# RWKV pairs written out, block transposes on VectorE, the sample chunk beside the first, a fused state step

### What does this kernel compute?

```python
def _wkv_step(S, inp):
    r, w, k, v, a, b = inp
    sa = jnp.einsum('bhvk,bhk->bhv', S, a)
    S = S * w[:, :, None, :] + sa[..., None] * b[:, :, None, :] + v[..., None] * k[:, :, None, :]
    return S, jnp.einsum('bhvk,bhk->bhv', S, r)
...
    gates = jax.nn.sigmoid(zg).reshape(B, T, N_BRANCH, D_MODEL)
    mixed = (gates[:, :, 0] * (o_a @ lw['p_a']) + gates[:, :, 1] * (o_b @ lw['p_b'])
             + gates[:, :, 2] * (o_m @ lw['p_m']))
```

### What does the change do?

The loop over the pairs is written out in the program on all five engines, with waits against constants and without `settle`. The turning of `vb`, `bh`, `kh`, of the input state and of the two final states goes from TensorE (with a copy by ScalarE or VectorE) to VectorE: `turn` is one transpose of all 32x32 blocks and four that write the blocks off the diagonal to the other side. The second copy of the inverse is a block transpose of the first on VectorE, at the start and after levels 0 to 3; L980 and L1007 go. `rw_gram` is raised by the last Gram matmul instead of after a drain. The sample chunk is worked in the first round beside chunk 0, so that there are four rounds (`ROUNDS`); chunk 0 has no state product. The value part of the state's change is issued ahead of U, the value part of W1 ahead of the state, and the next state is one operation on VectorE with the decay folded into `se` and a scaled state kept in `S1`. Of the 32 merge quarters, five instead of four stand ahead of the Gram products, eight instead of ten in the rounds, and one behind the rounds.

```diff
+
+        ROUNDS = ((0, NCH - 1), (1,), (2,), (3,))
+        NR = len(ROUNDS)
...
-            with sp.Fori(1, PAIRS) as j:
+            for j in range(1, PAIRS):
                 for q in range(4):
-                    sp.wait_ge(s("mg_mm"), 10 * j + (MG_LAST[q] - 10))
-                    settle(sp)
-                    for d_, s_ in merge_strips(j, q)(q):
-                        sp.dma_start(d_, s_).then_inc(full[q], 16)
+                    strip(R_PAIR + 4 * j + q, merge_strips(j, q))
...
-            with pe.Fori(0, PAIRS) as j:
...
-                merge_mms(4)
+                merge_mms(5)
 
                 pe.wait_ge(s("rw_hat"), j + 1)
-                settle(pe)
...
-                        mm(b2[hs, o2:o2 + P], kh[hs, cs], ra, start=True, stop=True)
-                        mm(bank[5][hs, CH * c:CH * c + CH], RA[hs, c, 0, :], bh[hs, cs], start=True, stop=True)
-
-                for f in range(3 * NCH):
-                    m_, c = divmod(f, NCH)
-                    for hs in halfs:
-                        mm(bank[6 + f // 8][hs, CH * (f % 8):CH * (f % 8) + CH], (vb, bh, kh)[m_][hs, CH * c:CH * c + CH],
-                           id64[hs, :], start=True, stop=True)
-                pe.drain()
-                pe.sem_inc(s("rw_gram"), 1)
+                        ins = mm(b2[hs, o2:o2 + P], kh[hs, cs], ra, start=True, stop=True)
+                ins.then_inc(s("rw_gram"), 1)
                 merge_mms(2)
...
                 pe.wait_ge(s("rw_T"), j + 1)
-                settle(pe)
...
                     pe.wait_ge(s("rw_lvPm"), 5 * j + l + 1)
-                    settle(pe)
                     for c in range(NCH):
                         for hs in halfs:
-                            if l < 4:
-                                mm(bank[3][hs, CH * c:CH * c + CH], TT[hs, 1, c, :], PM[hs, c, :], start=True, stop=True)
                             ins = mm(bank[4][hs, CH * c:CH * c + CH], PM[hs, c, :], TT[hs, 1, c, :], start=True, stop=True)
                     ins.then_inc(s("rw_lvTT"), 1)
                     merge_mms(1)
                 pe.wait_ge(s("rw_lvT"), 5 * j + 5)
-                settle(pe)
-
...
-                pe.wait_ge(s("rw_tok"), j + 1)
-                settle(pe)
-                for hs in halfs:
-                    mm(bank[7][hs, 0:CH], SIst[hs, :], id64[hs, :], start=True, stop=True)
-                pe.drain()
-                pe.sem_inc(s("rw_sini"), 1)
-                for c in range(NCH):
-                    S0 = S0s[:, c % 2, :]
-                    cs = slice(CH * c, CH * c + CH)
-                    pe.wait_ge(s("rw_s0"), NCH * j + c + 1)
-                    settle(pe)
-                    for hs in halfs:
-                        mm(bank[2][hs, 0:CH], RA[hs, c, 0, :], S0[hs, :], start=True, stop=False)
-                        ins = mm(bank[2][hs, 0:CH], Gm[hs, c, 1, 0:CH], tokm[hs, c, :], start=False, stop=True)
+
+                for r, chunks in enumerate(ROUNDS):
+                    st = (bank[4 + 2 * (r % 2)], bank[7])
+                    for x, c in enumerate(chunks):
+                        for hs in halfs:
+                            ins = mm(bank[2][hs, CH * x:CH * x + CH], Gm[hs, c, 1, 0:CH], tokm[hs, c, :], start=True, stop=c == 0)
+                    pe.wait_ge(s("rw_s0"), NR * j + r + 1)
+                    for x, c in enumerate(chunks):
+                        for hs in halfs:
+                            if c:
+                                ins = mm(bank[2][hs, CH * x:CH * x + CH], RA[hs, c, 0, :], S0s[hs, c % 2, :], start=False, stop=True)
...
-                    pe.wait_ge(s("rw_w1c"), NCH * j + c + 1)
-                    settle(pe)
-                    for hs in halfs:
-                        ins = mm(bank[3][hs, 0:CH], TT[hs, 1, c, :], W1[hs, :], start=True, stop=True)
+                    pe.wait_ge(s("rw_w1c"), NR * j + r + 1)
+                    for x, c in enumerate(chunks):
+                        for hs in halfs:
+                            ins = mm(bank[3][hs, CH * x:CH * x + CH], TT[hs, 1, c, :], W1[hs, x, :], start=True, stop=True)
...
+                    for x, c in enumerate(chunks):
+                        for hs in halfs:
+                            mm(st[x][hs, 0:CH], tokm[hs, 2 * NCH + c, :], tokm[hs, c, :], start=True, stop=False)
...
+                    for x, c in enumerate(chunks):
+                        for hs in halfs:
+                            ins = mm(st[x][hs, 0:CH], tokm[hs, NCH + c, :], U[hs, x, :], start=False, stop=True)
...
+                    for x, c in enumerate(chunks):
+                        cs = slice(CH * c, CH * c + CH)
+                        for hs in halfs:
+                            mm(bank[5][hs, cs], tokm[hs, c, :], Gm[hs, c, 1, CH:P], start=True, stop=False)
+                            if c:
+                                mm(bank[5][hs, cs], S0s[hs, c % 2, :], RA[hs, c, 1, :], start=False, stop=False)
+                            ins = mm(bank[5][hs, cs], U[hs, x, :], Gm[hs, c, 0, CH:P], start=False, stop=True)
                 ins.then_inc(s("rw_y"), 1)
+                merge_mms(1)
 
...
-                settle(pe)
-                for n_ in range(2):
-                    for hs in halfs:
-                        mm(bank[6][hs, CH * n_:CH * n_ + CH], SF[hs, n_, :], id64[hs, :], start=True, stop=True)
-
...
-
-                pe.wait_ge(s("rw_so"), j + 1)
...
-                act.wait_ge(s("rw_gram"), j + 1)
-                A(tokm[:, 0:8, :], bank[6][:, :].rearrange("p (c t) -> p c t", c=8), ACT.Copy)
-                A(tokm[:, 8:15, :], bank[7][:, 0:448].rearrange("p (c t) -> p c t", c=7), ACT.Copy).then_inc(s("rw_tok"), 1)
...
-                act.wait_ge(s("rw_mean"), j + 1)
-                act.wait_ge(s("so_free"), primed(j))
-                A(SOb, bank[6][:, 0:P].rearrange("p (n k) -> p n k", n=2), ACT.Copy).then_inc(s("rw_so"), 1)
...
-            with dve.Fori(0, PAIRS) as j:
...
+                V.tensor_tensor(vec["se"], vec["ee"][:, 0:3], vec["em"][:, 1:4], ALU.mult)
...
+                def turn(dst, src):
+
+                    V.transpose(dst, src)
+                    dr()
+                    for b in (0, 64):
+                        lo, hi = slice(b, b + 32), slice(b + 32, b + 64)
+                        V.transpose(dst[lo, :, 32:64], src[hi, :, 0:32])
+                        V.transpose(dst[hi, :, 0:32], src[lo, :, 32:64])
...
+                turn(tokm[:, 0:NCH, :], chunks_of(vb))
                 dve.wait_ge(s("rw_gram"), j + 1)
...
-                for x in range(2):
-                    V.tensor_tensor(Gm[:, 0:4, x, :], bank[2 + x][:, :].rearrange("p (c t) -> p c t", c=4), bc(m2, 4), ALU.mult)
+                V.tensor_tensor(Gm[:, 0:4, 0, :], bank[2][:, :].rearrange("p (c t) -> p c t", c=4), bc(m2, 4), ALU.mult)
                 V.tensor_tensor(Gm[:, 4, :, :], bank[4][:, 0:256].rearrange("p (c t) -> p c t", c=2), bc(m2, 2), ALU.mult)
-                V.tensor_tensor(TT[:, 0, :, :], bank[5][:, 0:TPAD].rearrange("p (c t) -> p c t", c=NCH), bc(CON[:, K_LV:K_LV + CH], NCH), ALU.mult)
...
                 V.tensor_tensor(TT[:, 1, :, :], Gm[:, :, 0, 0:CH], bc(CON[:, K_M1T:K_M1T + CH], NCH), ALU.mult)
                 dr()
-                ttv = TT.rearrange("p a c t -> p (a c) t")
-                V.tensor_tensor(ttv, ttv, bc(id64, 2 * NCH), ALU.add)
+                V.tensor_tensor(TT[:, 1, :, :], TT[:, 1, :, :], bc(id64, NCH), ALU.add)
+                dr()
+                V.transpose(TT[:, 0, :, :], TT[:, 1, :, :])
                 dr()
                 dve.sem_inc(s("rw_T"), 1)
+                V.tensor_tensor(Gm[:, 0:4, 1, :], bank[3][:, :].rearrange("p (c t) -> p c t", c=4), bc(m2, 4), ALU.mult)
                 merge(1)
...
                     dve.sem_inc(s("rw_lvPm"), 1)
-                    if l == 3:
+                    if l == 0:
+                        turn(tokm[:, NCH:2 * NCH, :], chunks_of(bh))
+                    elif l == 1:
+                        turn(tokm[:, 2 * NCH:3 * NCH, :], chunks_of(kh))
+                    elif l == 2:
                         merge(3)
+                    elif l == 3:
+                        dve.wait_ge(s("rw_stage"), 80 * j + 80)
+                        turn(chunks_of(S1), chunks_of(SIst))
+                        dr()
+                        dve.sem_inc(s("rw_sini"), 1)
+                        V.tensor_scalar(S0s[:, 0, :], S1, vec["em"][:, NCH - 1:NCH], None, ALU.mult)
+                        dr()
+                        V.tensor_scalar(S1, S0s[:, 0, :], vec["ee"][:, NCH - 1:NCH], None, ALU.mult)
                     dve.wait_ge(s("rw_lvTT"), 5 * j + l + 1)
-                    for x in range(2):
-                        if x or l < 4:
-                            V.tensor_tensor(TT[:, x, :, :], TT[:, x, :, :], bank[3 + x][:, 0:TPAD].rearrange("p (c t) -> p c t", c=NCH), ALU.add)
```

(81 more changed lines are left out.)

8 lines of the change are left out of this document (2 added, 6 removed).

### Where does the old version spend its time?

The page is one execution under the profiler, slowest core; times in us unless marked ns, Lnnn a source line. Parts: engine busy times, 40 slices in busy tenths (PEclk is TensorE's granted clock), DMA queues, the critical chain, the costliest instruction groups (busy, mean ns, idle before and its releaser), DMA issues.

```text
span 2192.5 us, 30178 instructions
## 1 busy us (share of the span) xinstructions
PE 2083.6 (95%) x12653; PEld 1408.8 (64%) x12653; DVE 544.8 (25%) x1446; ACT 274.2 (13%) x648; POOL 63.3 (3%) x116
## 2 busy tenths in 40 slices
PE   7999999999999999999999999999997999988996
PEld 4767788877777776777777776777775333333332
DVE  3062222122213232332323233222002122211112
ACT  2131121221101011010101011000002000000002
POOL 0100000000000000000000000000000000000000
PEclk9999999999999999999999999999998999999999
DMA  9663335333242322231323223155533799999996
GB/s 289 113 195 116 128 115 179 128 116 116 89 145 81 113 84 92 66 119 39 119 76 120 79 79 117 38 219 171 195 136 139 310 427 428 427 426 428 427 428 252
DMA packets 190619, 403.63 MB, mean 184 GB/s; under 512 B 11520, under 2 KB 165840, under 8 KB 176848
## 3 DMA queue, kind: packets, MB, share of 16 engines
q1 hardware_dynamic: 182064, 380.95, 47.7%
q0 software_dynamic: 6112, 18.61, 3.1%
q10 hardware_dynamic: 2368, 3.02, 0.4%
HBM read 391.87 MB, written 10.67 MB: 184 GB/s over the span
## 4 chain that ended last, share of the span: by engine, by line
PE 83%; DMA 9%; DVE 3%; issue 2%; DVEq 1%; ACT 1%; ACTq 0%; SPq 0%
PE bank L739 20%; PE bank L943 15%; PE bank L1176 6%; PE bank L945 6%; PE bank L1107 5%; PE bank L737 5%; PE bank L1209 3%; PE bank L1226 3%; PE bank L1074 3%; DMA ring<-in_w 3%; DMA Z<-in_w 3%; DMA SC<-in_w 3%; PE bank L999 1%; PE bank L1007 1%; PE bank L1008 1%
## 5 line engine op out<-in xcount | busy, mean ns | idle before, releaser
L739 PE MATMUL bank<-uT,ring 128*128 128x288 f32 (+2 forms) x1792 | 454.8, 410 | 0.6 <-DVE uT L1585 0.6
L943 PE MATMUL bank<-uT,ring 128*128 128x288 f32 x1536 | 407.2, 414 | 0.0
L739 PEld LDWEIGHTS bank<-uT,ring 128*128 128x128 f32 (+2 forms) x1792 | 333.3, 189 | 99.5 <-issue 8.0
L943 PEld LDWEIGHTS bank<-uT,ring 128*128 128x128 f32 x1536 | 281.9, 190 | 78.7 <-issue 3.1
L1176 PE MATMUL bank<-ring,Z 128*64 128x512 f32 x480 | 138.5, 613 | 8.5 <-issue 8.5
L945 PE MATMUL bank<-Z,ring 128*128 128x288 f32 x512 | 138.9, 417 | 1.9 <-issue 1.9
L1107 PE MATMUL bank<-SC,ring 128*128 128x288 f32 x512 | 128.4, 409 | 1.1 <-DVEq L342 1.1
L1176 PE MATMUL bank<-Z 128*64 128x512 f32 x336 | 117.9, 610 | 6.8 <-issue 6.8
L737 PE MATMUL bank<-ring,Z 128*128 128x256 f32 x512 | 117.4, 382 | 0.0
L1107 PEld LDWEIGHTS bank<-SC,ring 128*128 128x128 f32 x512 | 96.0, 190 | 29.6 <-DVEq L342 1.6
L945 PEld LDWEIGHTS bank<-Z,ring 128*128 128x128 f32 x512 | 92.7, 189 | 27.0 <-issue 2.8
(11 more groups left out here) (386 smaller groups left out, 1985.5 us busy)
## 6 DMA issues: line engine op xcount, KB each, us to landing
ring<-in_w_in SPq DMA_DIRECT2D x102, 1024.0 KB, 7.8
ring<-in_w SPq DMA_DIRECT2D x42, 2048.0 KB, 31.7
Z<-in_w SPq DMA_DIRECT2D x33, 2048.0 KB, 31.2
SC<-in_w SPq DMA_DIRECT2D x21, 2048.0 KB, 30.3
ring<-in_w_mem_kv SPq DMA_DIRECT2D x16, 1024.0 KB, 7.1
ring<-in_w_o SPq DMA_DIRECT2D x16, 1024.0 KB, 7.9
ring<-in_p_b SPq DMA_DIRECT2D x8, 1024.0 KB, 5.8
ring<-in_p_m SPq DMA_DIRECT2D x8, 1024.0 KB, 8.3
```

Of the source, the lines that this page charges most:

```text
L739: ins = mm(bank[t][0:w, 0:T], rslot[q][:, c, w0:w0 + w], uT[:, c, :], start=c == 0, stop=c == KC - 1)
L943: ins = mm(b[:, 0:T], rslot[q][:, c, P * t:P * t + P], uT[:, c, :], start=c == 0, stop=c == last - 1)
```

### How fast was the old version?

| | us |
|---|---|
| median of 3 runs (2196.6 to 2199.74) | 2198.42 |
| the profiled execution | 2194.33 |
| its span, first to last instruction | 2192.5 |
| start of the LoRA products, first pair | 678.4 |
| start of the projection behind the loop | 1459.0 |

### What did the forecast say?

The loop over eight pairs was taken as a queue of TensorE work. Stages summed to 86.35 us a pair against 97.33, 87.8 us less in all; from the median 2198.42 that gave 2111 us, range 2096 to 2136.

### Did it help?

Change in run time: -4.3%.

The changed kernel takes 2103.93 us (median of 4 runs, 2103.58 to 2104.51) against 2198.03 us (4 runs, 2196.60 to 2199.74): a ratio of 0.9572, 95% interval 0.9555 to 0.9588. The forecast was 2111 (2096 to 2136). The profiled execution took 2103.92 us, its span is 2102.1 us.

A forecast was written before the change was run, and what follows sets the result against it.

The forecast's parts named there:

- head: Between a pair's LoRA matmuls and the two quarters: five merge quarters plus Gram passes, 12.09 us, against 13.72 before.
- levels: Five levels building the inverse on TensorE: four lose the second copy's passes, 31.2 us a pair before, 28.7 after.
- state: Rounds from the levels to the mean matmul: 32.55 us with five rounds before, 25.68 with four after.
- VectorE's cover: Transposes moved to VectorE fit under TensorE's work, costed at nothing; each microsecond over would cost 8 us in the whole.
- the plain price: A 320-column block transpose on VectorE was priced like a plain addition of that width, 0.45 us.
- (a): Rival: turns on VectorE do not fit; at 5 ns a column, 48 us over in all, about 2159; chance 0.07.
- (b): Rival: VectorE transposes run at the reciprocal's 6.8 ns a column, making the kernel slower, about 2228; chance 0.03.
- (d): Rival: the shorter loop is paid back behind it, so the time stays 2198; chance 0.03.
- rival (c): Fetching the written-out pairs' code starves TensorE, gain gone at 11 us a pair late; 2198 to 2240; chance 0.04.
- TensorE paid for its returns: Estimate: if TensorE, like VectorE, stalled at seven loop returns, writing out gains 5.5 us more: 2105.
- The form of the loop: Writing out the pairs was costed at nothing on TensorE, whose rows run on between pairs without idle.
- the fifth quarter at the head: One more merge quarter ahead of the Gram products makes VectorE's `rw_hat` early by 1.5 us, ending a 0.49 us wait.

### Why was the prediction right?

The mechanism held: the loop is a queue of TensorE's, and what leaves it is the gain. The stages, forecast and read from the pair at 937.00:

| stage | forecast, us | read, us |
|---|---|---|
| LoRA products | 2.54 | 939.54 - 937.00 = 2.54 |
| head | 12.09 | 951.82 - 939.54 = 12.28 |
| two quarters | 4.05 | 955.89 - 951.82 = 4.07 |
| levels | 28.7 | 984.55 - 955.89 = 28.66 |
| state | 25.68 | 1010.09 - 984.55 = 25.54 |
| mean to next pair | 13.29 | 1023.28 - 1010.09 = 13.19 |
| pair | 86.35 | 86.28 |

**The levels** have direct evidence in both directions: products back, 6.36 us a level; turns doubled, TensorE waits. **VectorE's cover** was taken from the right rows: the plain price (0.45 us for 320 columns) was low by 0.06 and put it just outside the 0.4 to 0.5 us that were to show it, a half-turn of 0.33 us was met by 0.336, a turn of 1.9 by 2.0, in a gap of 2.2. The forecast of 1 us to spare behind the turn was right too, by the doubled turns. Rivals (a) and (b) fall by the price alone, (d) by the unchanged 733 us behind the loop.

The Trainium skill (VectorE: DVE Perf Modes, The three transpose paths) gives 311 ns for a bfloat16 block transpose of 128x128; here the float32 one takes 311 ns as well. The estimate that stretched it to 320 columns, 0.78 us, was too high, since part of the 311 ns is there once for each instruction: 511 ns measured.

**The state's rounds**: the fused step is worth 0.30 us a time where it was put at 0.31. **The sample chunk's round** was costed only within the sum of the state stage (25.68, read 25.54); the experiment gives it 2.24 us a pair, partly through the quarter that it frees for the wait ahead of the mean.

**Fetching** (rival (c)) did not starve TensorE. The row of the instruction queue in the seven pairs of after, then all queues of before from 800 to 1350 us, where five returns of its loop lie:

```profile
q8 instruction: 36, 0.59, 0.4%
```

```profile
q1 hardware_dynamic: 47174, 47.57, 27.6%
q0 software_dynamic: 1152, 1.26, 0.7%
```

The 7 instruction packets of the earlier trace rows all lie in the first pair of before; its seven other pairs moved none. Written out, 36 moved in the seven pairs, and no idle time without a releaser appeared within them. So the 0.8 us that VectorE idled at each return were no fetch, and the prediction read that row wrongly where it said that the trace agrees on VectorE; what the 0.8 us are stays open. The Trainium skill (Runtime: NRT & Kernel Launch, Instruction fetch mechanics) has a taken branch outside the resident pages stall and straight code fetched ahead. The second agrees with the rows of after; for the first this loop shows no case, as nothing was fetched at its returns. Had TensorE paid for its returns, the time would have been 2105. It came out near that, but by luck and not by that mechanism: TensorE showed no idle time at a return in either loop form, and what straight code gave it came by shorter waits.

**What was off, 7 us.** Three terms were mis-sized (1.4, 0.6 and 3.7 us). Of the last 1 us, 0.7 lies ahead of and behind the loop, and 0.4 is the median of before, 2198.03 with a fourth run instead of 2198.42.
- The form of the loop was costed at nothing. In this kernel it is worth 1.4 us at the loop's end, where a wait of 1.9 us became 0.5; the sum by pairs does not contain the end. It is worth another 1.4 us within the pairs, which is part of the next term: with the loops kept, a pair takes 86.46 us, 0.11 more than forecast.
- The pair was 0.07 us shorter than forecast, 0.6 us in all.
- The saving was taken from the median of the runs. From profile to profile the time fell by 2194.33 - 2103.92 = 90.4 us, from median to median by 94.1: the profiled execution of before was 3.7 us quicker than the median of its runs, that of after was at its median. The sum of 87.8 us was one of rows of that one execution. Why before's other runs are slower is not settled. The short falls of the granted clock come at different places in different executions, and one costs some 1.7 us, but no trace of those runs shows one.

One reason in the prediction was wrong without changing the sum: the fifth quarter at the head was to make `rw_hat` early. It does so only with the hardware loops; written out, four quarters do as well.

The runs that undo one part sum to 6.2 + 25.4 + 12.5 + 16.3 + 4.5 = 64.9 of the 94.1 us. The parts are not independent (the loop's form alone gives 14.8 from the one side and 6.2 from the other, of which its rows show 2.8), and the passes that turned the states were undone in no run, nor was the value part of the rounds that is now issued early.

### What carries over to other kernels?

Where one engine is busy 96% of a loop, cost a change by the passes and stage changes that leave its queue, and then ask of each step moved to another engine whether it fits the gap that the same trace shows there; here both could be read to a tenth of a microsecond from rows of before. When work is dealt out anew, follow each wait that stands ahead of the critical operation in an engine's order: one quarter moved by one stage cost 1.8 us a pair, through a wait that had nothing to do with the edit. Take a sum of rows against the execution it was read from, and give the distance to the median as a term of its own.

### What did the hardware show unexpectedly?

In a hardware loop ScalarE's table load (1.28 us) came behind the wait of the operation that needs it, twice a pair; in the same code written out it came directly behind the last activation, once, and cost nothing. A block transpose of float32 on VectorE costs 311 ns for 128 columns and 511 for 320, about 1.04 ns a column and 180 ns once; on 32 partitions it is hardly cheaper, 236 ns for 64 columns against 245 on 128 partitions, and 336 for 160. The hardware loop, 844 TensorE passes in a pair, moved no instruction packet in seven pairs; the changed loop, written out, moved 36.
